# Turning the normed rows inside the output product, and running the router's product behind it

**Profiler page.** One profiled execution on the slowest core, in us unless ns is written; L12 is line 12 of the kernel. 1 busy time (PEld: TensorE's weight loads), 2 busy tenths in 40 slices (PEclk: granted clock), 3 DMA queues, 4 the chain that ended last, 5 costly groups with the idle time before them and its releaser, 6 DMA issues. The chain is left out here.

```text
span 2737.7 us, 56277 instructions
## 1 busy us (share of the span) xinstructions
PE 2463.8 (90%) x18693; PEld 1463.4 (53%) x18694; DVE 1638.0 (60%) x2879; ACT 1466.5 (54%) x2197; POOL 1126.7 (41%) x737
## 2 busy tenths in 40 slices
PE   6888879999999999999999969986599999999991
PEld 2455546666566666666665645553355555555550
DVE  3566645454555545455554535556689787886873
ACT  3566545565564655566564623232567566655653
POOL 0000026355453545455353520022366666665661
PEclk9999999999999999999999989997799999999996
DMA  7222128587684858678484883342999999998977
GB/s 267 93 93 92 46 58 164 110 156 149 117 153 94 170 99 160 128 141 159 96 161 94 163 221 120 127 139 93 318 337 355 321 307 293 336 344 263 316 213 272
DMA packets 767096, 502.17 MB, mean 183 GB/s; under 512 B 622483, under 2 KB 640571, under 8 KB 766993
## 3 DMA queue, kind: packets, MB, share of 16 engines
q1 hardware_dynamic: 742544, 458.17, 61.5%
q0 software_dynamic: 24496, 43.30, 7.3%
HBM read 303.82 MB, written 56.74 MB: 132 GB/s over the span
## 5 line engine op out<-in xcount | busy, mean ns | idle before, releaser
L874 POOL TENSOR_TENSOR attend_split<-attend_prob,attend_split 128x1024 f16<-128x1024 f32 (+1 forms) x256 | 601.6, 2371 | 600.3 <-ACT attend_split L932 600.3
L925 ACT ACTIVATE attend_prob<-attend_s_ps,attend_neg_max 128x1024 f32<-128x1024 f32 (+1 forms) x384 | 343.2, 897 | 410.2 <-DVE attend_neg_max L1025 410.2
L1019 DVE TENSOR_REDUCE attend_mx<-attend_s_ps 128x1 f32<-128x512 f32 (+1 forms) x640 | 393.1, 635 | 127.8 <-PE attend_s_ps L1140 113.2
L1152 PE MATMUL attend_o_ps<-attend_v,attend_pT 128*128 128x256 f16 x2304 | 399.0, 274 | 23.7 <-DMA attend_pT<-attend_split 20.2
L1154 PE MATMUL attend_o_ps<-attend_v,attend_pT 128*128 128x128 f16 x2304 | 391.5, 220 | 0.0
L932 ACT ACTIVATE attend_split<-attend_prob 128x1024 f16<-128x1024 f32 (+1 forms) x256 | 297.2, 1161 | 4.1
L2166 PE MATMUL experts_gu_ps<-gate_up_hi,experts_xThi 128*64 128x512 f16 x1280 | 252.4, 384 | 13.7 <-DVE gate_up_lo L1846 11.7
L1152 PEld LDWEIGHTS attend_o_ps<-attend_v,attend_pT 128*128 128x128 f16 x2304 | 226.7, 98 | 55.9 <-DMA attend_pT<-attend_split 18.9
L2166 PE MATMUL experts_gu_ps<-gate_up_lo,experts_xThi 128*64 128x512 f16 x1280 | 251.2, 381 | 0.0
L2166 PE MATMUL experts_gu_ps<-gate_up_hi,experts_xTlo 128*64 128x512 f16 x1280 | 251.2, 381 | 0.0
L1997 POOL DMA_INDIRECT x<-experts_y_out,experts_target x80 | 197.0, 2463 | 131.3 <-DVE experts_y_out L2104 112.1
(11 more groups left out here) (284 smaller groups left out, 4725.3 us busy)
## 6 DMA issues: line engine op xcount, KB each, us to landing
shared<-in_w_up SPq DMA_DIRECT2D x64, 1024.0 KB, 10.0
down_raw<-in_w_down SPq DMA_DIRECT2D x64, 1024.0 KB, 10.8
shared<-in_w_gate SPq DMA_DIRECT2D x32, 1024.0 KB, 7.9
gate_raw<-in_w_gate SPq DMA_DIRECT2D x32, 1024.0 KB, 9.6
shared<-in_mod_w SPq DMA_DIRECT2D x8, 2048.0 KB, 8.1
project_x_t<-in_xc SPq DMA_DIRECT2D x9, 1024.0 KB, 8.6
attn<-attend_o_out SPq DMA_DIRECT2D x128, 64.0 KB, 1.6
gate_up_hi<-attn SPq DMA_DIRECT2D x16, 512.0 KB, 3.9
```

Of the source, the lines that this page charges most:

```text
L874: pool.tensor_tensor(split[part][par][:, 1, :], prob[:, cols[part][0]:cols[part][1]], split[part][par][:, 0, :], ALU.subtract).then_inc(lo ...
L925: act.activation(prob[:, k0:k1], row[:, k0:k1], ACT.Exp, bias=neg_max[:, 1:2], scale=SOFTMAX_SCALE, accum_out=rsum[:, n:n + 1]).then_inc(s ...
L1019: step.did(dve.tensor_reduce(mx[:, c:c + 1], s_ps[:, c, 0:SB[c][1]], AX.X, ALU.max))
L1152: pe.matmul(o_ps[:, 0:2 * VD], pT[part][par][:, j, :], v[:, key, :, :].rearrange("p a n -> p (a n)"), start=(key == 0), stop=False)
```

**Timings so far.**

- median of 3 runs: 2745.47 us (2743.97 to 2751.61)
- profiled execution, own time: 2739.33 us
- span of its trace: 2737.7 us
- TensorE matmul busy: 2463.8 us (90%)
- VectorE busy: 1638.0 us (60%)
- ScalarE busy: 1466.5 us (54%)
- GpSimd busy: 1126.7 us (41%)
- granted TensorE clock, mean: 0.956

**Computes.**

```python
y_l = o.transpose(1, 0, 2, 3, 4).reshape(B, S, MLA_HEADS * MLA_V) @ w_o
...
x_lat = x_lat + g1_l * y_l
h2_l = rmsnorm(x_lat, norm2_g[i]) * (1 + sc2_l) + sh2_l
...
p_grp = jax.nn.softmax(hf @ w_grp + b_grp, axis=-1)
w_g, g_idx = lax.top_k(p_grp, 1)
logit_e = (hf @ w_rt + b_rt).reshape(N, MOE_GROUPS, MOE_PER_GROUP)
...
w_e, e_idx = lax.top_k(jax.nn.softmax(logit_e, axis=-1), MOE_TOPK)
```

**Modification.** Turning the normed rows (`router_T`) and the router's product (`router_product`) become two functions. In `step`, the output product of tile t now turns the normed rows of tile t-1 behind its sixth chunk of eight, then runs its last two chunks, and the router's product of tile t-1 follows it. The output product's semaphore `y_full` is raised before the router's product. The steps t = 1 to 8 and 10 to 14 take this form. Step 9 and the last two tiles are written out by hand around the ranks and keep `product` and `router` as before, and the order of the fills of the PSUM banks stays the same. No other engine's program is changed.

```diff
-            def product(n, par):
+            TURN_AT = 6
+
+            def product(n, par, behind=None):
                 pe.wait_ge(t_free[1], n + 1 if isinstance(n, int) and n < 2 else 2 * n - 1)
                 pe.wait_ge(t_free[0], n + 1 if isinstance(n, int) and n < 2 else 2 * n - 1)
                 if not (isinstance(n, int) and n < 2):
                     pe.wait_ge(x1_ready, n - 1)
                 for k in range(DC):
+                    if behind is not None and k == TURN_AT:
+                        router_T(behind, 1 - par)
                     for c in range(2):
                         ins = three_pass(pe, y_ps[par][:, c * BANK:(c + 1) * BANK], [t[:, par, k, :] for t in aT],
                                          [t[:, k, c * BANK:(c + 1) * BANK] for t in w_o], k == 0, k == DC - 1)
                 ins.then_inc(y_full, 1)
-
-            def router(n, par):
+                if behind is not None:
+                    router_product(behind, 1 - par)
+
+            def turned(n):
+                late = isinstance(n, int) and n >= NT - 2
+                return (2 * NT - 2 + (n - NT + 2)) if late else 2 * n + 3
+
+            def router_T(n, par):
                 if isinstance(n, int) and n == 0:
                     pe.wait_ge(small_in, 16 * SMALL)
                 pe.wait_ge(h2_ready, n + 1)
-                late = isinstance(n, int) and n >= NT - 2
-                cnt = (2 * NT - 2 + (n - NT + 2)) if late else 2 * n + 3
-                transposes(h2[:, par, :], h2_fill(n), cnt)
+                transposes(h2[:, par, :], h2_fill(n), turned(n))
+
+            def router_product(n, par):
                 for i in range(2):
-                    pe.wait_ge(t_free[i], cnt + 1)
+                    pe.wait_ge(t_free[i], turned(n) + 1)
                 if not (isinstance(n, int) and n < 2):
                     pe.wait_ge(lg_ready, n - 1)
                 for k in range(DC):
                     ins = pe.matmul(lg_ps[par][:, 0:4 + EXPERTS], h2T[:, par, k, :], w_r[:, k, :], start=(k == 0), stop=(k == DC - 1))
                 ins.then_inc(lg_full, 1)
 
+            def router(n, par):
+                router_T(n, par)
+                router_product(n, par)
+
...
             def step(t, par):
                 attn_T(t + 1, 1 - par)
-                product(t, par)
-                router(t - 1, 1 - par)
+                product(t, par, t - 1)
```

**Estimate beforehand.** TensorE was taken to set the routing stage's pace; 4.4 us from shorter waits less 2 us in step 10 left 2.4 us, with 3 us from the clock put at 5 us: 2740.5 us, range 2731 to 2749.

**After the run.** The edit saved 0.51% of the run time.

The changed kernel takes 2728.74 us (median of 11 runs, 2726.43 to 2741.67) against 2743.09 us for the kernel before (11 runs). The ratio is 0.9949 with a 95% interval of 0.9936 to 0.9962: faster by 0.51%, 10.4 to 17.6 us. The profiled execution took 2727.25 us, with a span of 2725.6 us against 2737.7 us.

What follows compares the result with a forecast made beforehand.

Steps and rivals of the forecast that it cites:

- the first two terms: Route stage: 3 us from fewer stretches at the low clock, and 4.4 us from shorter waits in 12 steps.
- Where the time is bound: Route stage: TensorE sets the pace, its wait for ScalarE's copies is 11.5 us, and the stage's end moves with it.
- What a removed gap is worth: TensorE's 0.78 us wait for ScalarE's copies goes in 13 steps: 10 us of at most 11.5 us.
- The new wait for the norm: Before the turning: TensorE waits about 0.4 us for VectorE's norm, leaving a gain of 0.37 us a step.
- Step 10: VectorE places the first part's tokens before its residual; the norm wait grows to about 3 us, 2 us net loss.
- The clock: After turning, idle time and router's product: four low-clock stretches of 1.7 us; about half may go, 3 us.

**Why the prediction was wrong.**

The main cause first. The kernel became 0.51% faster (0.38 to 0.64%), 2728.74 us against 2743.09 us. In the traces the stretch of the route stage from the first router's product to the second ranks is 11.5 us shorter. That is the sum of two parts of like size and a small loss. Four stretches at 1.2 GHz, each of which had cost 1.7 us, are gone (6.8 us). Eleven steady steps became shorter by some 0.6 us each (6.3 us), because ScalarE's copies are no longer waited for. Steps 9 and 10 took 1.6 us longer. The prediction named all three and gave them 3 us, 4.4 us and a loss of 2 us, rounded to 5 us in total, for 2740.5 us and a range of 2731 to 2749 us. The step that failed is the size of the first two terms, the clock above all: half of the falls were to go, and all went.

The measured 2728.74 us is 11.8 us less than the forecast. Of these, 6.5 us are the stage (11.5 us instead of 5 us). Another 2.4 us are no fault of the sum: it started from 2745.47 us, the median of three runs, and eleven runs gave 2743.09 us. The other 2.9 us aren't in the traced stages. The range reached down to 14.5 us less than its starting time, and the measured gain is 14.4 us; so that the time lies just below the range is owed in part to that starting time, while the two terms were too small in any case.

**Where the time is bound: right.** TensorE set the pace of the stage. The wait for ScalarE's copies fell from 11.5 to 0.8 us, and the end of the stage moved with TensorE: the stage's last matmul started 10.6 us earlier in the trace. Of the span's 12.1 us, the stretch has 11.5 us; it began 0.8 us later, and what follows it took 1.4 us less. Differences of that size aren't shown to be the change's: that last part took 858.5 and 860.0 us in two traces of the kernel before, and 857.1 and 865.6 us in two of the changed one.

**What a removed gap is worth: too small.** The prediction took the 0.78 us of idle time that the profile shows ahead of the router's product in a step of the kernel before. With the turning put behind the seventh chunk, where neither wait is left, a step took 13.84 us against 14.87 to 15.00 us before, so the old gap had cost 1.03 to 1.16 us. A shown gap begins at the modelled end of the last turned block. Measured by starts it is larger: turning to router's product was 1.82 us or more before (1702.10 to 1703.92), while turning to the next output matmul is 0.88 us where nothing waits (1672.64 to 1673.52). That leaves 0.94 us or more for the gap, and from the start of the router's product to that of the next turning it is 1.70 us in the changed kernel instead of 1.78 to 1.80 us. Over the eleven steady steps this alone is some 3 us more than forecast.

**The new wait for the norm: right.** Forecast as 0.4 us a step, it cost 0.41 to 0.52 us (steps of 14.25 to 14.36 us against 13.84 us). The profile writes 0.2 to 0.3 us beside it, for the same reason as above. Turning behind the fifth chunk stretched the steps to 15.54 to 15.66 us, 1.3 us more, the time of one chunk (6 matmuls 0.216 us apart): VectorE's chain really is what the turning waits for. The net per step was therefore 0.6 us and not 0.37 us.

**Step 10: the loss near in one trace, larger in the other.** Here VectorE first places the first part's tokens, so the norm comes late. The forecast was a wait of 3 us and 2 us lost. In the first trace of the changed kernel steps 9 and 10 together lost 1.6 us: the new wait was 1.27 us, because ten output matmuls ran at the low clock behind the long wait of step 9 and not four as before, so TensorE reached the turning later and had less to wait. In the second trace three ran at the low clock, the wait was 2.62 us, near the forecast, and a fall of the clock followed it, which the forecast did not have: 3.2 us lost. That the first trace came near 2 us is in part luck.

**The clock: the direction right, the size less than half.** The prediction priced a low-clock stretch at 1.7 us, which held, and expected about half of four to go, 3 us; its only reason for the half was that the idle time is split in two. All four went, 6.8 us, in both traces of the changed kernel. The decisive run kept the old order and only filled the copies' gap with eight matmuls whose result nobody reads: steady steps stayed 14.87 to 14.91 us, the stretches vanished, the stage became 6.8 us shorter and the kernel 0.38% faster (0.21 to 0.54%). The granted clock on record for each run says the same: its mean was 0.958 with the gap filled (10 runs) and 0.958 in the changed kernel (15 runs on two occasions), against 0.954 in the kernel before (32 runs on two chips). The traced executions of the kernel before had 0.956. The difference of 0.002 is, as an estimate, about 11 us more at the low clock in a usual execution of the kernel before than in its traces (twice 0.002 of 2745 us, since the low clock is half of the full one). By the falls seen here, 1.7 us for 3.4 us, these would cost up to half as much; so the traces may understate the clock's part. Where those 11 us lie isn't shown. The Trainium skill, "TensorE: Matmul & The Clock Gate", section "What's actually happening", says that the gate sets the clock by how busy the engine was recently, and that "the default state is throttled, and activity releases the throttle"; the traces agree, in that more activity in the gap kept the clock at 1.00 and that the falls are to 1.2 GHz.

**Which idle time brings the fall.** Not any. With the turning put behind the fifth chunk there are 1.5 to 1.9 us of idle time ahead of it and output matmuls right behind it, and no steady step fell. In step 10, the wait of 1.27 us in one trace of the changed kernel and that of 1.39 us with the turning behind the seventh chunk were followed by no fall; that of 2.62 us in the other trace and that of 3.76 us with the turning behind the fifth chunk were followed by one each. With turning, a gap of 0.8 us and the router's product in direct succession inside the output product, seven steady steps fell, and the kernel was no faster than before (ratio 0.9992, 0.9973 to 1.0011). The succession of turning (1.0 us), gap (0.8 us) and router's product (1.9 us) with nothing between is what the kernels with falls in steady steps share. Filling the gap alone ended the falls, with both thin products left where they were. Which of the two thin products weighs more, and why just those four of the thirteen steps fell in both traces, stays open.

**What to carry to other kernels.**

A wait of TensorE between two products of little work can cost more than its length: put dense work of another tile into it, or even matmuls whose result nobody reads if none is at hand, and count the low-clock stretches behind it as part of its price (here 6.8 us of four stretches, in thirteen steps with a gap). Measure a gap from start to start of the instructions, against a place where the same two instructions follow each other without a wait; the idle time that the profile shows was too small here, 0.78 us for 1.03 us and 0.3 us for 0.5 us. And when work is moved earlier to cover one wait, the place is a balance between the two producers, here VectorE's norm and ScalarE's copies: with the turning behind chunk 5, 6 and 7 of eight the step took 15.6, 14.3 and 13.84 us.

**What was unexpected of the hardware.**

- Adding work made the kernel faster: 8 float16 matmuls of 192 columns in each of 13 steps, in time that was idle, took 0.38% off (0.21 to 0.54%).
- An idle stretch of 0.8 us between two thin products was followed by 3.4 us at 1.2 GHz in 4 of 13 steps, while 1.5 to 1.9 us of idle time ahead of the turning alone, with dense matmuls before and behind, was followed by none in the steady steps.
- A longer stay at the low clock can hide a later wait: in step 10 of the changed kernel the wait for the norm was 1.27 us where ten output matmuls had run slow, and 2.62 us where three had.
